# A hybrid encoder layer: two transposes of the chunk loop as DMAs, and the MLP's norm applied behind the MLP

## The diff under test

Both transposes become SBUF-to-SBUF transposing DMAs that SyncE issues (`dma_start_transpose`), in one queue with the residual's loads of x. The norm in front of the MLP is no longer applied to its input: since relu(r u)^2 = r^2 relu(u)^2 for a positive r, the row's squared factor r^2 = 1/(mean of squares + EPS) multiplies the output of the down-projection. GpSimd only converts the tile to bf16 (`PX`), the gain goes into the up weights on VectorE (`gains_up`), and the squares (`XS`) are summed in the loop's tail, three in each iteration with up-projection blocks. The calls of every engine's step are put in another order.

```diff
+            def gains_up(fg):
+                sl = fg % 2
+                V.wait_ge(d_wup[sl], (32, 16)[sl] * (fg // 2 + 1))
+                for dc in range(8):
+                    w = wup0(dc) if sl == 0 else wup1[:, dc, :]
+                    V.tensor_scalar(w, w, pcol[:, C_LNMLP + dc:C_LNMLP + dc + 1], None, ALU.mult).then_inc(v_gup, 1)
...
                 def sp5():
                     Y.wait_ge(v_mixE, 8)
-                    for t in range(NT):
-                        if t >= 2:
-                            Y.wait_ge(v_xa[0], t - 1)
-                            Y.wait_ge(v_xa[1], t - 1)
-                        Y.dma_start(out=xt6[t % 2][:], in_=x_d[tk(t), :]).then_inc(d_x6[t % 2], 16)
+                    for step in range(NT + 6):
+                        c = step - 3
+                        if 0 <= c < NT:
+                            Y.wait_ge(a_yn, c + 1)
+                            if c >= 4:
+                                Y.wait_ge(p_o[0], c - 3)
+                                Y.wait_ge(p_o[1], c - 3)
+                            Y.dma_start_transpose(out=mixs[c % 4][:], in_=ynb[c % 2]).then_inc(d_mix[c % 2], 16)
+                        t = step - 5
+                        if 0 <= t < NT:
+                            Y.wait_ge(g_xn6, t + 1)
+                            Y.dma_start_transpose(out=hT[:, :, tk(t)], in_=xn6[t % 2]).then_inc(d_hT6[t % 2], 16)
+                        t = step - 3
+                        if 0 <= t < NT:
+                            if t >= 2:
+                                Y.wait_ge(v_xa[0], t - 1)
+                                Y.wait_ge(v_xa[1], t - 1)
+                            Y.dma_start(out=xt6[t % 2][:], in_=x_d[tk(t), :]).then_inc(d_x6[t % 2], 16)
...
                     def O(half, t):
-                        T.wait_ge(a_mx, t + 1)
+                        T.wait_ge(d_mix[t % 2], 16 * (t // 2 + 1))
...
-                    def TR(c):
...
-                    def T6(t):
...
                     def U(iu):
-                            T.wait_ge(d_wup[0], 32)
+                            T.wait_ge(v_gup, 8)
...
-                        T.wait_ge(v_hT6, 4 * tb + 4)
+                        T.wait_ge(d_hT6[0], 32 * tb + 32)
+                        T.wait_ge(d_hT6[1], 32 * tb + 32)
...
                     for s in range(NT + 7):
+                        Z(0, 0, s)
                         Z(1, 0, s)
-                        Z(0, 0, s)
-                        O(1, s - 4)
                         O(0, s - 4)
-                        TR(s - 3)
+                        YO(0, s - 1)
+                        Z(0, 1, s)
+                        Y_(0, s - 1)
                         if 0 <= s - 1 < NB:
                             pe_st(NB + s - 1)
-                        YO(0, s - 1)
-                        Y_(0, s - 1)
+                        YO(1, s - 1)
                         Z(1, 1, s)
-                        T6(s - 6)
-                        YO(1, s - 1)
-                        Z(0, 1, s)
+                        O(1, s - 4)
                         Y_(1, s - 1)
...
-                    def MX(c):
...
                     def XS(t):
                         A.wait_ge(v_xa[0], t + 1)
                         A.wait_ge(v_xa[1], t + 1)
-                        if t >= 2:
-                            A.wait_ge(p_t6, t - 1)
-                        A.activation(xn6[t % 2].rearrange("p (a b) -> p a b", b=512), BIG[:, :, t, :], AF.Square, scale=D ** -0.5, accum_out=ss6[:, t, 0:1]).then_inc(a_xs, 1)
-
-                    def XN(t):
...
+                        if t == 0:
+                            A.wait_ge(p_yo, 2 * NT)
+                        else:
+                            A.wait_ge(a_xs, t)
+                        A.activation(sq6, BIG[:, :, t, :], AF.Square, scale=D ** -0.5, accum_out=ss6[:, t:t + 1]).then_inc(a_xs, 1)
                     for s in range(NT + 7):
-                        XN(s - 6)
-                        YN(s - 3)
+                        E(0, 0, s)
                         if 0 <= s - 2 < NB:
                             act_pv(NB + s - 2)
                         E(1, 0, s)
-                        E(0, 0, s)
-                        XS(s - 5)
-                        MX(s - 3)
+                        YN(s - 3)
+                        E(0, 1, s)
+                        E(1, 1, s)
                         SQ(s - 2)
-                        E(1, 1, s)
-                        E(0, 1, s)
...
                             relu(2 * (s - NT - 1))
+                            XS(3 * (s - NT - 1))
+                            XS(3 * (s - NT - 1) + 1)
                             relu(2 * (s - NT - 1) + 1)
+                            XS(3 * (s - NT - 1) + 2)
...
-                    def HE(t):
...
                     for s in range(NT + 7):
-                        XA(1, s - 4)
+                        T1(0, s - 1)
                         if 0 <= s - 1 < NB:
                             dve_sm(NB + s - 1)
-                        T1(0, s - 1)
+                        T1(1, s - 1)
                         M(0, s)
                         XA(0, s - 4)
-                        T1(1, s - 1)
                         if 0 <= s - 1 < NB:
                             dve_sa(NB + s - 1)
+                        XA(1, s - 4)
                         M(1, s)
-                        HE(s - 6)
                         U(s - 1)
+                        if s == 4:
+                            gains_up(0)
+                    V.wait_ge(a_xs, NT)
+                    V.tensor_scalar(ss6[:], ss6[:], EPS, None, ALU.add).then_inc(v_e6, 1)
+                    V.wait_ge(v_e6, 1)
+                    V.reciprocal(ss6[:], ss6[:]).then_inc(v_r6, 1)
...
-                    def R6(t):
+                    def PX(t):
...
-                        G.wait_ge(a_xs, t + 1)
-                        g_then(G.tensor_scalar(ss6[:, t, 1:2], ss6[:, t, 0:1], EPS, None, ALU.add))
-                        G.tensor_tensor(ss6[:, t, 1:2], ss6[:, t, 1:2], mhalf[:, 0:1], ALU.pow).then_inc(g_r6, 1)
+                        G.wait_ge(v_xa[0], t + 1)
+                        G.wait_ge(v_xa[1], t + 1)
+                        if t >= 2:
+                            G.wait_ge(d_hT6[t % 2], 16 * (t // 2))
+                        G.tensor_copy(xn6[t % 2].rearrange("p (a b) -> p a b", b=512), BIG[:, :, t, :]).then_inc(g_xn6, 1)
...
                     for s in range(NT + 7):
+                        XD(s)
                         YG(s - 2)
-                        R6(s - 5)
                         if s < NB:
                             pool_xw(NB + s)
+                        TS(s - 1)
                         R5(s - 2)
-                        TS(s - 1)
-                        XD(s)
+                        PX(s - 4)
...
                 def pe6():
...
                         if fg > 0:
-                            T.wait_ge(d_wup[sl], (32, 16)[sl] * (fg // 2 + 1))
+                            T.wait_ge(v_gup, 8 * (fg + 1))
...
-                        V.tensor_tensor(BIG[:, half, t, :], BIG[:, half, t, :], psD[n % 4], ALU.add).then_inc(v_acc, 1)
+                        if n == 0:
+                            V.wait_ge(v_r6, 1)
+                        V.scalar_tensor_tensor(BIG[:, half, t, :], psD[n % 4], ss6[:, t:t + 1], BIG[:, half, t, :], ALU.mult, ALU.add).then_inc(v_acc, 1)
+                        if n % 32 == 23 and n // 32 + 1 < NFG:
+                            gains_up(n // 32 + 1)
```

More of the change, by code:

```diff
@@ L858, in build_nc @@
         t1 = sbS("t1", [128, 2, 512])
+        ss6 = sbS("ss6", [128, NT])
         rl = [t1[:].rearrange("p a b -> p (a b)").bitcast(BF16)[:, 512 * i:512 * (i + 1)] for i in range(2)]
@@ L863, in build_nc @@
         d_wup, d_wdn = [sem("d_wup0"), sem("d_wup1")], [sem("d_wdn0"), sem("d_wdn1")]
-        v_hT6, p_u, a_rl, g_act, p_dn, v_acc, d_out = sem("v_hT6"), sem("p_u"), sem("a_rl"), sem("g_act"), sem("p_dn"), sem("v_acc"), sem("d_out")
+        d_hT6, p_u, a_rl, g_act, p_dn, v_acc, d_out = [sem("d_hT6_0"), sem("d_hT6_1")], sem("p_u"), sem("a_rl"), sem("g_act"), sem("p_dn"), sem("v_acc"), sem("d_out")
         with ExitStack() as ps_all:
@@ L909, in build_nc @@
                 state = [sb5(f"state{i}", [128, 512]) for i in range(2)]
-                prevf = [sb5(f"prevf{i}", [128, 512], BF16) for i in range(2)]
+                prevf2 = sb5("prevf", [128, 2, 512], BF16)
+                prevf = [prevf2[:, i] for i in range(2)]
+                sq6 = prevf2[:]
                 Et = [sb5(f"Et{g}", [128, 8, 128], BF16) for g in range(2)]
@@ L918, in build_nc @@
                 ss5 = sb5("ss5", [128, NT, 4])
-                ss6 = sb5("ss6", [128, NT, 2])
                 ynb = [PREP[:, i].bitcast(BF16) for i in range(2)]
@@ L929, in build_nc @@
                 v_M, g_xd, p_y, p_yo, v_t1, g_ts, v_u = [sem("v_M0"), sem("v_M1")], sem("g_xd"), sem("p_y"), sem("p_yo"), sem("v_t1"), sem("g_ts"), sem("v_u")
```

(16 more changed lines are left out.)

## The computation

```python
def rms_norm(x, g):
    xf = x.astype(jnp.float32)
    y = xf * lax.rsqrt(jnp.mean(xf * xf, axis=-1, keepdims=True) + EPS)
    return (y * g.astype(jnp.float32)).astype(x.dtype)
...
    y = y_f + y_b + d_skip[:, None] * xs
    y = y.reshape(b, s, SSM_INNER) * jax.nn.silu(z)
    y = rms_norm(y.reshape(b, s, SSM_GROUPS, SSM_INNER // SSM_GROUPS),
                 ssm_norm_g.reshape(SSM_GROUPS, SSM_INNER // SSM_GROUPS))
...
    x = x + jnp.concatenate([attn, ssm], axis=-1) @ w_out
    hm = rms_norm(x, ln_mlp_g)
    x = x + jnp.square(jax.nn.relu(hm @ w_mlp_up)) @ w_mlp_down
```

## Where the time went without the edit

| | before |
|---|---|
| time, median of 3 runs | 1118.87 us (1114.73 to 1253.17) |
| profiled execution: time, and span of its slowest core | 1118.36 us, 1117.1 us |
| spans of the eight cores | 1109.3 to 1117.1 us |
| busy: TensorE, ScalarE, VectorE, GpSimd | 90%, 54%, 48%, 39% of the span |
| chain that ended last | TensorE 79%, GpSimd 8%, issue 5%, VectorE 3%, ScalarE 3%, DMA 1% |
| SyncE's queue | x for the norm and x for the residual, 16 loads of 512 KB each, 3.5 to 3.9 us to landing; 16 stores |

### Profiler output for the unedited kernel

One profiled execution on the slowest core, in us unless ns is written; L12 is line 12 of the kernel. 1 busy time (PEld: TensorE's weight loads), 2 busy tenths in 40 slices (PEclk: granted clock), 3 DMA queues, 4 the chain that ended last, 5 costly groups with the idle time before them and its releaser, 6 DMA issues.

```text
span 1117.1 us, 24403 instructions; the slowest of 8 cores (1109.3 to 1117.1 us)
## 1 busy us (share of the span) xinstructions
PE 1003.6 (90%) x7488; PEld 543.2 (49%) x7598; DVE 536.9 (48%) x960; ACT 603.7 (54%) x1161; POOL 432.0 (39%) x614
## 2 busy tenths in 40 slices
PE   0767769999999999698899988999999999999998
PEld 0444445555556666444566643444444444444443
DVE  4677961242242331436799951707070707070707
ACT  2677669999999998646688863030303030303030
POOL 6888850000051000035888854160516051605050
PEclk9898869999999998887999999999999999999999
DMA  6822000000030000023312140822222222222007
GB/s 122 163 78 76 1 2 2 2 1 2 2 40 2 2 2 2 1 65 50 58 59 76 58 95 1 114 38 38 38 38 39 38 38 38 38 38 38 1 1 301
DMA packets 28254, 50.41 MB, mean 45 GB/s; under 512 B 3170, under 2 KB 13666, under 8 KB 28132
## 3 DMA queue, kind: packets, MB, share of 16 engines
q0 software_dynamic: 18736, 23.56, 14.7%
q1 hardware_dynamic: 9396, 25.29, 6.8%
HBM read 64.02 MB, written 8.39 MB: 65 GB/s over the span
## 4 chain that ended last, share of the span: by engine, by line
PE 79%; POOL 8%; issue 5%; DVE 3%; ACT 3%; DMA 1%; POOLq 0%; ACTq 0%; DVEq 0%
PE p_ps_l L572 10%; PE p_ps_o L1480 10%; PE p_ps_z L1464 9%; PE p_ps_o L647 6%; PE p_ps_st L1480 5%; PE p_ps_tr L1480 5%; PE p_psX L585 4%; PE p_ps_yo L1464 4%; PE p_ps_y L1464 4%; PE p_ps_o L1006 3%; POOL s_xn L472 2%; PE p_ps_o L1092 2%; PE p_ps_o L1090 2%; PE p_psC L619 1%; DMA s_wukv<-w_ukv 1%
## 5 line engine op out<-in xcount | busy, mean ns | idle before, releaser
L669 ACT ACTIVATE s_PT<-p_ps_l 128x512 bf16<-128x512 f32 x512 | 276.4, 610 | 16.6 <-PE p_ps_l L572 12.6
L572 PE MATMUL p_ps_l<-s_QT,s_BIG 96*128 96x512 bf16 x512 | 199.2, 390 | 6.6 <-ACT s_PT L669 4.8
L899 ACT ACTIVATE s_t<-p_ps_z 128x512 bf16<-128x512 f32 x64 | 38.2, 597 | 269.2 <-PE p_ps_z L1464 254.9
L905 POOL TENSOR_TENSOR s_QT<-s_t 128x512 bf16<-128x512 bf16 x128 | 132.8, 1038 | 127.9 <-ACT s_t L899 123.1
L647 PEld LDWEIGHTS p_ps_o<-s_Vt,s_PT 128*128 128x128 bf16 x2048 | 124.7, 99 | 94.4 <-issue 11.6
L647 PE MATMUL p_ps_o<-s_Vt,s_PT 128*128 128x65 bf16 x2048 | 148.1, 196 | 2.8 <-ACT s_PT L669 0.4
L1493 DVE TENSOR_TENSOR s_BIG<-s_BIG,p_ps_st 128x512 f32<-128x512 f32 x64 | 44.0, 688 | 218.6 <-PE p_ps_st L1480 218.5
L835 POOL TENSOR_SCALAR s_ssa<-s_ssa 128x4 f32<-128x4 f32 x4 | 0.9, 228 | 281.9 <-DVE s_attn L765 281.9
L1493 DVE TENSOR_TENSOR s_BIG<-s_BIG,p_ps_o 128x512 f32<-128x512 f32 x128 | 87.9, 688 | 21.9 <-PE p_ps_o L1480 21.6
L585 PE MATMUL p_psX<-s_hT,s_wB 128*128 128x512 bf16 x230 | 87.2, 379 | 2.5 <-DVE s_TAB L794 2.5
L1480 PE MATMUL p_ps_o<-s_QT 128*128 128x512 bf16 x251 | 60.0, 379 | 0.3
(11 more groups left out here) (268 smaller groups left out, 2000.5 us busy)
## 6 DMA issues: line engine op xcount, KB each, us to landing
s_BIG<-x SPq DMA_DIRECT2D x16, 512.0 KB, 3.9
s_xt<-x SPq DMA_DIRECT2D x16, 512.0 KB, 3.5
out<-s_BIG SPq DMA_DIRECT2D x16, 512.0 KB, 3.1
s_QT<-w_up POOLq DMA_DIRECT2D x8, 512.0 KB, 9.7
s_QT<-w_dn POOLq DMA_DIRECT2D x8, 512.0 KB, 8.0
s_wup<-w_up POOLq DMA_DIRECT2D x4, 1024.0 KB, 10.8
s_wdn<-w_dn POOLq DMA_DIRECT2D x4, 1024.0 KB, 9.9
s_wB<-w_in POOLq DMA_DIRECT2D x8, 256.0 KB, 11.6
```

The costliest lines, as they stand in the source:

```text
L572: T.matmul(ps_l[step % NPL][:], lhsT=KT[:, h, tk(kt)], rhs=QT[0:96, qc, h, :], start=True, stop=True).then_inc(p_L, 1)
L669: A.activation(PT[i % NPT][:], ps_l[i % NPL][:], AF.Exp, scale=1.0).then_inc(a_E, 1)
L899: A.activation(rl[iu % 2], psU[iu % 4][:], AF.Relu).then_inc(a_rl, 1)
L905: G.tensor_tensor(actT(iu % 4, iu // 4 % 4), rl[iu % 2], rl[iu % 2], ALU.mult).then_inc(g_act, 1)
```

## Timing with the edit

About level: a run takes 0.2% less time than it did.

| | before | after |
|---|---|---|
| time, median of 42 runs each | 1118.64 us | 1116.28 us |
| ratio to before | 1 | 0.998 (95% interval 0.9972 to 0.9989) |
| profiled span of the slowest core | 1117.1 us | 1115.6 us |
| chunk loop: first to last weight load of the decay matrices, median of the cores | 122.6 us | 119.2 us |
| tail: from there to the first weight load of the down-projection | 55.4 us | 53.4 us |

What follows compares the result with a forecast made beforehand. TensorE was taken to bound the chunk loop, with GpSimd next. From 1118.9 us, 10.7 us went for the transposes and 2 us for handovers, and 3 us came back for the tail's squares: about 1109 us, range 1094 to 1134 us.

Steps and rivals of the forecast that it cites:

- the sum, 1118.9 - 10.7 - 2 + 3: Whole kernel: 1118.9 us, less 10.7 for transposes, less 2 for handovers, plus 3 for squares in the tail, about 1109 us.
- the wait for a transposing DMA: Chunk loop: the output projection might wait in order for slow transposing DMAs, over 2 us more per step; not in the sum.
- the norm's gains on VectorE: MLP: multiplying the gain into the up weights falls on VectorE, which has room there; no time in the sum.
- TensorE's two transposes: Chunk loop: taking both off TensorE, which sets the pace, saves 0.22 and 0.45 us, together 0.67 us per step.
- GpSimd allows little more: Chunk loop: GpSimd would have about 7.4 to 7.7 us per step against TensorE's 7.6 us, so little beyond 10.7 us.
- sixteen chunks of this, 10.7 us: Chunk loop: 0.67 us saved per step on TensorE, about 10.7 us over sixteen chunks.
- sixteen squares in the tail: Loop's tail: 16.9 us of squares among the relus make ScalarE somewhat slower than TensorE, an estimated 3 us lost.
- ScalarE, which scaled the tile and copied behind the transposes, doesn't bind: Chunk loop: relieving ScalarE of a scaling and a copy gains nothing apart from short handovers, which may add some 2 us.
- strongest way to a slower kernel: Every step: 128 KB and 256 KB transposes queue with a 512 KB load; at some 10.5 us together, about 1150 us.

## Review

### Why the prediction was wrong

The prediction was 1109 us, 1094 to 1134 us: a gain of about 10 us. Measured were 1116.28 us, 0.998 of before: the way was right and the time is in the range, but the gain is 2.4 us (2.2 us by the ratio), a quarter of what was forecast.

The step that failed is a pair of terms that the sum, 1118.9 - 10.7 - 2 + 3, put at nothing: the wait for a transposing DMA, which it named only as a danger of every step and priced at zero, and the norm's gains on VectorE, "which has room there".

The main cause: the change with its three bad places mended is worth about 15 us, but 13.2 us of it were given back by the order of other work, most of all by one weight load that filled the DMA engines at the moment when TensorE waited for a transposing DMA. With this load three steps later, a block of VectorE work in the MLP moved into that engine's idle time and a like block in the loop spread over eight steps, the kernel took 0.9862 of the time before (0.9841 to 0.9884). With the load moved alone it took 0.9919, 6.8 us better than the change as it stands; with the MLP's block moved alone 0.9954, 2.9 us better; with the loop's block spread alone 0.9969, 1.2 us better, which is not clear of noise. What the transposes alone are worth is not shown: the change also moves the norm and reorders every engine's calls, and no run takes these apart.

- The prediction took TensorE's two transposes, 0.22 + 0.45 us per step, as the gain, and said that GpSimd allows little more. Right for the steady step, which fell from about 8.3 to 7.49 us, the 0.67 us and some 0.1 us more. GpSimd was indeed close behind: with the block in the loop spread it was busy 58.14 of 60 us and the step went to 7.7 to 7.9 us.
- It counted sixteen chunks of this, 10.7 us. Right in sum, but not all in the loop: the stretch with decay matrices held 13 of the small transposes and 10 of the large ones, 7.4 us, and the tail held the others. The loop fell by 3.4 us as the change stands and by 7.3 us with the block spread; that this meets 7.4 us is partly luck, because GpSimd paced the steps there.
- It said that the MLP's gains fall on VectorE, "which has room there". This step failed. VectorE had room by its share, not where the blocks were put. In the loop eight multiplications took 5.4 us in one piece and TensorE waited 4.2 us; in the MLP a block of eight took 2.2 us between two accumulations and held a PSUM bank back in each of seven groups. The MLP grew by 3.7 us; with six of the seven blocks moved to the up-projection it fell by 3.2 us.
- It gave the sixteen squares in the tail an estimated loss of 3 us, and took it that ScalarE, which scaled the tile and copied behind the transposes, doesn't bind. Both terms failed, and in the good direction. With the load moved, TensorE was busy 10.00 of 10 us beside the squares, and the tail took 45.1 us against 55.4 us before. In the kernel before, TensorE had waited 6.9 us in the tail for that scaling and that copy, and these waits went with them. The change is worth 10 us there, not minus 3.
- Its strongest way to a slower kernel was that the transposing DMAs and the load of x, about 10.5 us per step together, hold the output projection in every step. In the steady loop they did not: they landed after 2.5, 2.8 and 4.6 us (medians) and overlapped, and TensorE waited once, 1.2 us. A wait came in one step of the tail, where a single transposing DMA took 11.15 us; it was issued 0.14 us before GpSimd's load of the down weights. With the load moved and the order of its own queue as it was, none of these transposes took over 3.5 us on any core. The kernel before issues the same load at the same step, but no step of TensorE waits for a transposing DMA there. The prediction asked how long the DMAs take in a steady step and not what else the DMA engines carry in the tail.

The clock made the two holes dearer. After the wait of 6.1 us in the tail, four matmuls of the output projection took 1.87 us instead of 0.86 us, and the clock granted then was the lower of its two levels (0.50, that is 1.2 of 2.4 GHz):

```profile
659.00:663.00 4.00, 3.75 (x9) 1.35 (x10) 0.00 (x0) 0.00 (x0) 0.04 (x1) 0.50 1.17 201
```

TensorE had done nothing from 655 to 659 us; from 665 us on the granted clock was 1.00 again. With the load moved it is 1.00 throughout from 650 to 680 us. The Trainium skill ("TensorE: Matmul & The Clock Gate", section "What's actually happening") says that the array's clock is throttled by default and that activity releases it; this trace agrees: 0.50 behind the idle stretch, 1.00 again behind the matmuls that followed.

The Trainium skill ("DMA: Bandwidth & Descriptors", section "SWDGE vs HWDGE vs iDMA") says that DMAs issued from GpSimd and from SyncE use the same DMA engines, which take turns between their queues. By that, another queue is no protection for a short DMA, and the trace agrees: 11.15 us on SyncE's queue while GpSimd's load was in flight, 3.3 us at most on the profiled core with that load three steps later.

### What to carry to other kernels

A transpose that moves from TensorE to a DMA becomes a short transfer on the critical path, so look for every bulk load that may be in flight when it is issued, on any queue, and move that load to where nobody waits for a DMA. Work that goes to an engine "with room" goes where that engine idles, in pieces no longer than the slack of its consumers (here the few PSUM banks that TensorE can fill ahead), and not as a block in its busy phase. When a change frees the bounding engine and the time hardly moves, cut both traces at the same instructions into stages: the gain and the losses then stand apart.

### What the runs showed of the hardware

The transposing DMAs are slow for their bytes. This is SyncE's queue of the kernel before and of the changed kernel (packets, MB, share of 16 engines' time over the span):

```profile
q1 hardware_dynamic: 9396, 25.29, 6.8%
```

```profile
q1 hardware_dynamic: 34996, 31.58, 10.7%
```

The 32 transposes add 25,600 packets, 6.29 MB (246 bytes a packet) and 3.9% of the span. That is 43.5 us of all 16 engines together, by estimate about 145 GB/s, while the rest of the queue, loads and stores of 2.7 KB a packet on the average, moved 25.29 MB in 6.8% or 76 us, about 333 GB/s. That time also depends on what else is in flight: with the load of the down weights three steps later the same queue took 9.9%, and the transposes come to some 183 GB/s. The Trainium skill ("DMA: Bandwidth & Descriptors", section "Latency and other measured facts") gives 261 GB/s for the DMA transposes of one kernel, with a non-contiguous middle dimension; these runs, with short transfers from SBUF to SBUF beside other traffic, show less.

The eight multiplications of 128x512 in bf16 took 5.4 us in the loop as one block, 0.75 us each on the average, while GpSimd was busy 9.77 of 10 us; over the whole kernel their median is 0.35 us and the longest 1.24 us. That GpSimd was busy does not explain it by itself: spread over eight steps, with GpSimd as busy, none of them took over 0.351 us. What made them longer in the block was not tested.
